# Gate matrices: half-row matmuls of neighbour tiles, in pairs of the two gates

## What was changed

For each output tile the neighbours' matmuls take only the 64 rows that hold weights (`LO` or `HI`). The order becomes: lower neighbour for gate 0 beside upper neighbour for gate 1; the full matmuls of both gates; upper neighbour for gate 0 beside lower neighbour for gate 1. Before the last of these groups TensorE waits for the first to be done (`a_halves`). The first and last tile of a band (`o` 0 and 4) have one neighbour only, so their half-row matmuls stand alone. Elsewhere several semaphores are merged into fewer (`pool_tables`, `late_copied`, `late_turned`, `late_tiles`, `mem_normed`, `mid_sums`), with their counts shifted.

```diff
-            mine = [(b, i) for b, (i, oo) in enumerate(BAND) if oo == o]
-            for g in range(2):
-                for m, (b, i) in enumerate(mine):
-                    last = nc.tensor.matmul(ps[4 + 2 * (t % 2) + g][:], gw[:, b, g], xc[:, 5 * grp + i],
-                                            start=m == 0, stop=m == len(mine) - 1)
+            full, low, high = ([(b, i) for b, (i, oo) in enumerate(BAND) if oo == o and i - o == e] for e in (0, 1, -1))
+            LO, HI, ALL = slice(0, 64), slice(64, P), slice(0, P)
+            first = [(rows_, b, i, g) for g in range(2) for rows_, part in ((LO, low), (HI, high))[g:g + 1] for b, i in part]
+            last_ = [(rows_, b, i, g) for g in range(2) for rows_, part in ((HI, high), (LO, low))[g:g + 1] for b, i in part]
+            middle = [(ALL, b, i, g) for g in range(2) for b, i in full]
+            seq = first + middle + last_
+            for m, (rows_, b, i, g) in enumerate(seq):
+                mine = [n_ for n_, e in enumerate(seq) if e[3] == g]
+                if m == len(first) + len(middle):
+                    pe.wait_ge(s("a_halves"), done(l) + t + 1)
+                last = nc.tensor.matmul(ps[4 + 2 * (t % 2) + g][:], gw[rows_, b, g], xc[rows_, 5 * grp + i],
+                                        start=m == mine[0], stop=m == mine[-1])
+                if m == len(first) - 1:
+                    last.then_inc(s("a_halves"), 1)
             last.then_inc(s("a_band"), 1)
```

More of the change, by code:

```diff
@@ L1058, in pool_dist @@
         nc.gpsimd.iota(distf[:], pattern=[[-4, P]], base=0, channel_multiplier=4,
-                       allow_small_or_imprecise_dtypes=True).then_inc(s("dist_iota"), 1)
+                       allow_small_or_imprecise_dtypes=True).then_inc(s("pool_tables"), 1)
     def dve_dist(dve):
-        dve.wait_ge(s("dist_iota"), 1)
+        dve.wait_ge(s("pool_tables"), 1)
         for n_, delta in enumerate(range(3, -4, -1)):
@@ L1100, in pe_rscol @@
                                     start=True, stop=True)
-        last.then_inc(s("rs_turned"), 1)
+        last.then_inc(s("mid_sums"), 1)
     def dve_rscol(dve):
-        dve.wait_ge(s("rs_turned"), 1)
-        nc.vector.tensor_copy(rscol[:, 0:4], ps[5][:, 0:4]).then_inc(s("rs_copied"), 1)
-        dve.wait_ge(s("rs_copied"), 1)
+        dve.wait_ge(s("mid_sums"), 2)
+        nc.vector.tensor_copy(rscol[:, 0:4], ps[5][:, 0:4]).then_inc(s("mem_normed"), 1)
+        dve.wait_ge(s("mem_normed"), 1)
     combos = [(h, i) for h in range(4) for i in range(4)]
@@ L1566, in dve_chunk_masks @@
         link(nc.vector.tensor_scalar(c64[:], i64[:], -1.0 / 64, None, ALU.add))
-        dve.wait_ge(s("token_numbers"), 3)
+        dve.wait_ge(s("pool_tables"), 4)
         link(nc.vector.tensor_tensor(mk[:, 0], srcf[:], tgtf[:], ALU.is_lt))
@@ L1584, in pool_tokens @@
         plink(nc.gpsimd.iota(srci[64:P], pattern=[[0, CH]], base=0, channel_multiplier=1))
[L1585 to L1590, removed]
+        nc.gpsimd.iota(tgti[:], pattern=[[1, CH]], base=0, channel_multiplier=0).then_inc(s("pool_tables"), 1)
+        pool.wait_ge(s("pool_tables"), 2)
+        nc.gpsimd.tensor_copy(srcf[:], srci[:]).then_inc(s("pool_tables"), 1)
+        pool.wait_ge(s("pool_tables"), 3)
+        nc.gpsimd.tensor_copy(tgtf[:], tgti[:]).then_inc(s("pool_tables"), 1)
+        pool.wait_ge(s("pool_tables"), 4)
     def both_halves(qs, fn):
@@ L1910, in pe_mem @@
     def pe_mem(pe):
-        pe.wait_ge(s("rs_copied"), 1)
-        for c in range(2):
-            pe.wait_ge(s("mem_normed"), c + 1)
+        pe.wait_ge(s("mem_normed"), 3)
         for t in range(ND):
@@ L1987, in pe_cross @@
             if h and i == 0:
-                pe.wait_ge(s("cx_pt"), 2 * h)
+                pe.wait_ge(s("late_copied"), 2 * h)
             for t in range(2):
                 last = nc.tensor.transpose(ps[6 + t][:, i * P:i * P + P], sx[:, n % 4, t * P:t * P + P], ident[:])
-            last.then_inc(s("cx_turned"), 1)
+            last.then_inc(s("late_turned"), 1)
             if i == 3:
-                pe.wait_ge(s("cx_pt"), 2 * h + 2)
+                pe.wait_ge(s("late_copied"), 2 * h + 2)
                 if h:
-                    pe.wait_ge(s("cx_y"), 2 * h)
+                    pe.wait_ge(s("late_tiles"), 2 * h)
                 for ct in range(2):
@@ L2000, in pe_cross @@
                 last.then_inc(s("cx_out"), 1)
-        pe.wait_ge(s("cx_y"), 8)
+        pe.wait_ge(s("late_tiles"), 8)
     def act_cross(act):
@@ L2010, in act_cross @@
                 h = n // 4 - 1
-                act.wait_ge(s("cx_turned"), 4 * h + 4)
+                act.wait_ge(s("late_turned"), 4 * h + 4)
                 if h:
@@ L2014, in act_cross @@
                 for t in range(2):
-                    act.activation(ptx[:, t], ps[6 + t][:], ACT.Copy).then_inc(s("cx_pt"), 1)
+                    act.activation(ptx[:, t], ps[6 + t][:], ACT.Copy).then_inc(s("late_copied"), 1)
         for t in range(ND):
-            act.wait_ge(s("cx_y"), t + 1)
+            act.wait_ge(s("late_tiles"), t + 1)
             act.activation(yh[:, t], qx[:, t], ACT.Copy).then_inc(acted, 1)
@@ L2023, in out_tiles @@
             for ct in range(2):
-                nc.vector.tensor_copy(qx[:, 2 * h + ct], ps[ct][:]).then_inc(s("cx_y"), 1)
+                nc.vector.tensor_copy(qx[:, 2 * h + ct], ps[ct][:]).then_inc(s("late_tiles"), 1)
         def top(n):
@@ L2028, in top @@
             if n >= 4:
-                dve.wait_ge(s("cx_turned"), n - 3)
+                dve.wait_ge(s("late_turned"), n - 3)
             link(nc.vector.tensor_reduce(stx[:, n % 4:n % 4 + 1], ps[4 + n % 2][:, 0:MEM], AX.X, ALU.max))
@@ L2149, in pe_final @@
                 if n_ >= 4:
-                    pe.wait_ge(s("out_copied"), n_ - 3)
+                    pe.wait_ge(s("late_copied"), 8 + n_ - 3)
                 if n_ < 2:
-                    pe.wait_ge(s("out_scaled"), 4 * half + 4)
+                    pe.wait_ge(s("late_tiles"), 8 + 4 * half + 4)
                 for k in range(4):
                     last = nc.tensor.transpose(ps[4 + n_ % 4][:, k * P:k * P + P], fo[:, 4 * half + k, c * P:c * P + P], ident[:])
-                last.then_inc(s("out_turned"), 1)
+                last.then_inc(s("late_turned"), 1)
     def dve_final(dve):
@@ L2160, in dve_final @@
             nc.vector.scalar_tensor_tensor(out=fo[:, t], in0=x[:, t], scalar=col(0, G_OUT + t), in1=rs[:],
-                                           op0=ALU.mult, op1=ALU.mult).then_inc(s("out_scaled"), 1)
+                                           op0=ALU.mult, op1=ALU.mult).then_inc(s("late_tiles"), 1)
     def act_final(act):
@@ L2165, in act_final @@
         for n_ in range(8):
-            act.wait_ge(s("out_turned"), n_ + 1)
-            nc.scalar.activation(xtok[:, n_ // 2, n_ % 2 * T:n_ % 2 * T + T], ps[4 + n_ % 4][:], ACT.Copy).then_inc(s("out_copied"), 1)
+            act.wait_ge(s("late_turned"), 16 + n_ + 1)
+            nc.scalar.activation(xtok[:, n_ // 2, n_ % 2 * T:n_ % 2 * T + T], ps[4 + n_ % 4][:], ACT.Copy).then_inc(s("late_copied"), 1)
     def sp_final(sp):
@@ L2171, in sp_final @@
         for c in range(4):
-            sp.wait_ge(s("out_copied"), 2 * c + 2)
+            sp.wait_ge(s("late_copied"), 8 + 2 * c + 2)
             sp.dma_start(o[:, c], xtok[:, c]).then_inc(s("out_stored"), 16)
```

## The computation

```python
xr = _causal_dwconv(xr, conv_w) + conv_b
xh = xr.reshape(b, s, A_HEADS, A_HEAD_DIM)          # 16 heads of 80
r = jax.nn.sigmoid(jnp.einsum("bshi,hij->bshj", xh, gate_a_w).reshape(b, s, D_RNN) + gate_a_b)
ig = jax.nn.sigmoid(jnp.einsum("bshi,hij->bshj", xh, gate_x_w).reshape(b, s, D_RNN) + gate_x_b)
log_a = -LRU_C * r.astype(jnp.float32) * jax.nn.softplus(-lam.astype(jnp.float32))
a = jnp.exp(log_a)
u = jnp.sqrt(-jnp.expm1(2.0 * log_a)) * (ig * xr).astype(jnp.float32)
_, hs = lax.associative_scan(_lru_combine, (a, u), axis=1)
```

## Where the time went without the edit

| what | value |
|---|---|
| time, median of 3 runs | 3677.74 us (3675.49 to 3683.1) |
| the profiled execution: its time, its span | 3676.37 us, 3674.2 us |
| TensorE busy with matmuls | 3536.7 us (96% of the span) |
| VectorE, ScalarE, GpSimd busy | 1827.8, 1145.6, 490.6 us |
| stretch of `pe_a` in layer 0 (93.0 to 138.4 us) | 45.4 us: TensorE busy 44.23, ScalarE 32.00, VectorE 26.15 |
| granted TensorE clock, the kernel; that stretch | 0.978; 1.00 |
| wait of TensorE in the gate projection behind it, for `wl` of line 417 | 5.3 us, once, in each of the two layers |

### One profiled run, no edit

How to read it: one execution, slowest core, us unless ns; L and a number is a source line. 1 busy time by engine, 2 the same in 40 slices (tenths; PEclk the granted TensorE clock), 3 DMA queues, 4 the chain that set the end, 5 groups by cost and what they waited for, 6 DMA issues and landing times. The chain is left out here.

```text
span 3674.2 us, 52665 instructions
## 1 busy us (share of the span) xinstructions
PE 3536.7 (96%) x21944; PEld 2888.8 (79%) x21944; DVE 1827.8 (50%) x2090; ACT 1145.6 (31%) x1325; POOL 490.6 (13%) x445
## 2 busy tenths in 40 slices
PE   7999999899999999999999999999999998999998
PEld 5578888778888888887578887887778996768886
DVE  7655244335244563346655244564786554455242
ACT  3632123222122232222632134233662222232222
POOL 1111011011011011010111013000241111111011
PEclk9999999889999999999999999999999998999998
DMA  3132323212322323223133323343321113313231
GB/s 124 60 96 92 102 93 97 69 58 94 101 92 92 103 92 103 92 95 107 60 96 95 100 92 104 103 132 95 95 73 60 38 44 130 103 46 103 92 103 58
DMA packets 313946, 329.07 MB, mean 90 GB/s; under 512 B 22819, under 2 KB 305446, under 8 KB 313255
## 3 DMA queue, kind: packets, MB, share of 16 engines
q1 hardware_dynamic: 306999, 302.87, 25.9%
q0 software_dynamic: 4464, 19.40, 1.6%
q10 hardware_dynamic: 2304, 4.20, 0.3%
HBM read 311.76 MB, written 14.68 MB: 89 GB/s over the span
## 5 line engine op out<-in xcount | busy, mean ns | idle before, releaser
L476 PE MATMUL ps<-xh,wh 128*128 128x512 f32 x2424 | 959.4, 396 | 24.4 <-DVE wl L417 21.0
L476 PE MATMUL ps<-xl,wh 128*128 128x512 f32 x2424 | 946.2, 390 | 0.0
L476 PE MATMUL ps<-xh,wl 128*128 128x512 f32 x2424 | 946.2, 390 | 0.0
L417 DVE TENSOR_TENSOR wl<-raw,wh 128x2048 fp32r<-128x2048 f32 (+2 forms) x287 | 642.6, 2240 | 457.4 <-ACT wh L412 456.8
L412 ACT ACTIVATE wh<-raw 128x2048 fp32r<-128x2048 f32 (+2 forms) x287 | 527.1, 1837 | 712.3 <-PE ps L476 678.2
L476 PEld LDWEIGHTS ps<-xh,wh 128*128 128x128 f32 x2424 | 457.0, 189 | 134.8 <-issue 36.2
L476 PEld LDWEIGHTS ps<-xl,wh 128*128 128x128 f32 x2424 | 457.2, 189 | 99.3 <-issue 5.8
L476 PEld LDWEIGHTS ps<-xh,wl 128*128 128x128 f32 x2424 | 456.8, 188 | 96.0
L476 PE MATMUL ps<-hh,wh 128*128 128x512 f32 x1280 | 498.3, 389 | 1.2 <-DVE wl L417 0.9
L476 PE MATMUL ps<-hl,wh 128*128 128x512 f32 x1280 | 497.9, 389 | 0.0
L476 PE MATMUL ps<-hh,wl 128*128 128x512 f32 x1280 | 497.9, 389 | 0.0
(11 more groups left out here) (403 smaller groups left out, 3660.4 us busy)
## 6 DMA issues: line engine op xcount, KB each, us to landing
raw<-in_mlp_w SPq DMA_DIRECT2D x128, 1024.0 KB, 5.2
raw<-in_ffn_w SPq DMA_DIRECT2D x32, 1024.0 KB, 5.3
raw<-in_w_in SPq DMA_DIRECT2D x31, 1024.0 KB, 5.3
raw<-in_a_w_in SPq DMA_DIRECT2D x20, 1024.0 KB, 5.0
raw<-in_c_w_in SPq DMA_DIRECT2D x12, 1024.0 KB, 5.1
raw<-in_a_w_out SPq DMA_DIRECT2D x16, 640.0 KB, 4.1
raw<-in_b_w_in SPq DMA_DIRECT2D x8, 1024.0 KB, 5.3
raw<-in_xa_wkv SPq DMA_DIRECT2D x8, 1024.0 KB, 5.6
```

The lines of the kernel that those rows point to most:

```text
L417: nc.vector.tensor_tensor(wl[:, p.slot(su), 0:n], raw[:, p.slot(su), 0:n], wh[:, p.slot(su), 0:n], ALU.subtract).then_inc(lower, 1)
L476: last = nc.tensor.matmul(banks[mt][:, 0:st.n], wt[at_, slot, k, mt * P:mt * P + P], ops[oi][at_, kk, 0:st.n], start=k == 0 and su == 0 an ...
```

## On the chip

The kernel needs nearly the same time, 0.29% less.

| | before | after |
|---|---|---|
| time, median of 9 runs each | 3676.2 us (3673.55 to 3683.1) | 3666.49 us (3663.27 to 3670.51) |
| ratio, 95% interval | | 0.9971 (0.9961 to 0.9981) |
| the profiled execution: span, granted clock | 3674.2 us, 0.978 | 3667.2 us, 0.976 |
| gate products, layer 0: first start to the next stage's first matmul | 93.10 to 138.75 us, 45.65 | 93.23 to 132.55 us, 39.32 |

The kernel became 0.29% faster, about 10.7 us (7.0 to 14.3 by the interval). 13.5 us were forecast.

The account below looks back on a forecast made before the run. The gate products were taken as bound by TensorE, with ScalarE's chain after the last sigmoid setting the end. TensorE's 14.5 us saving, partly limited by ScalarE, became 6.7 us a layer, 13.5 us in sum: 3664.2 us, between 3659.0 and 3672.0.

Parts of the forecast that it names:

- The main cause is the overlap: Gate products: two halves on different rows into different banks overlap, 1.06 us a pair against 1.73, saving 16 us in all.
- TensorE's saving: Gate products, both layers: 16 us from 24 pairs, less 1.6 us for 16 single halves, leaves some 14.5 us.
- what isn't hidden: Half-row passes in the gate products: about 0.1 us a pass is exposed, so a pair isn't half price (0.86).
- ScalarE and TensorE nearly balance: Gate sigmoids: ScalarE needs 7.7 us for two tiles, TensorE about 7.6 to 8, so little is lost.
- What follows the last sigmoid sets the end: After the gate products: last sigmoid about 6.7 us earlier in each layer, the 5.3 us wait after weight rounding stays.
- The way to the other side: Gate products: halves don't overlap beside full matmuls, 128 half-row passes pay 0.1 us each, giving 3690 us; slower had chance 0.04.

## Afterwards

### Why the prediction was right, and where a term was off

A plain float32 matmul leaves two passes in these traces, 0.429 us each in the gate products. The forecast was 3664.2 us, 13.5 us less, in a range of 3659.0 to 3672.0; measured were 3666.49 us and, later, 3664.73 us, 10.7 and 12.9 us less than the kernel before by the ratios.

- **The main cause is the overlap.** Two half-row matmuls on different 64 rows of TensorE's array run side by side. The forecast took it from another such pair in the trace before, whose two matmuls started within 0.01 us of each other. In the gate products eight half-row passes in pairs took 1.92 us, and 3.63 us once the order kept the two halves of the array apart; that kernel was 0.13% slower than the one before instead of 0.29% faster. The merged semaphores alone gave a ratio of 0.9999.
- **TensorE's saving was mis-sized, by two errors that nearly cancel**: forecast 14.5 us in both layers, before what ScalarE takes back; the gate products became 2 × (45.65 − 39.32) = 12.7 us shorter, waits included. The forecast had put 1.06 us on each of 12 pairs in a layer, and 0.1 us extra on each half that stands alone. The traces show another price: a pair takes as long as one full matmul, two passes of 0.429 us, and each change between full and half-row matmuls takes 0.195 us. A layer has 21 such changes, counted to the first matmul of the next stage, and 13 pairs, as two halves that were counted as single ran side by side (four passes in 1.06 us). That makes 13 × 0.858 − 21 × 0.195 = 7.1 us a layer, 14.1 in both. That the forecast came so near it is luck: it had two pairs too few, 1.7 us, and 6.4 us for what isn't hidden, where the 42 changes took 8.2. Two pairs that follow each other, at a tile boundary, pay one change going in and one coming out for both.
- **ScalarE and TensorE nearly balance**, as said, and it cost about what was forecast, 1 us in both layers. TensorE's waits for sigmoids grew by some 0.6 us a layer: before, 45.65 us less 104 passes leaves 1.0; after, from 107.69 to 110.22 and from 115.11 to 118.01 us, it took 2.53 and 2.90 us for what takes 1.91 elsewhere, 1.6 us more in all. That leaves 6.5 us of the 7.1, and 6.33 were measured. (The view of waits has 1.1 us after and 1.2 before, but from modelled ends.)
- **What follows the last sigmoid sets the end**, as said: the last sigmoid came 6.67 us earlier in layer 0 (forecast 6.7), the weight rounding behind it as well, and TensorE's wait for the split weights stayed at 5.1 us (5.3 before). The last sigmoid had waited 0.72 us for TensorE and now waits for nothing, so it gained a little more than TensorE did.
- **The way to the other side** was priced too high: 12.8 us for 128 half-row passes of 0.1 us each without overlap. The kernel without overlap was 4.8 us slower (1.1 to 8.1), and its gate products took 3.03 us more in a layer (48.68 for 45.65), as only the changes are paid, not each pass.
- **What the end shows of it varies.** In the profiled runs the lead is 13.68 us when the second gate layer is done and 7.0 us at the end. TensorE's granted clock between 2755 and 2800 us was 0.92 before and 0.79 after. The kernel with the old gate products and the merged semaphores had 0.73 there and fell 7.8 us behind the kernel before between 2355 and 3047 us, with no change of its time on average (a ratio of 0.9999), and a second trace of the kernel after had 0.73 as well, so the loss there is no wait that the half-row matmuls bring. The times point the same way: when the kernel after was timed again, runs with a mean granted clock of 0.978 or 0.979 took 3676.0 us with the kernel before (median of 8) and 3662.9 us with the kernel after (3), 13.2 us less; at 0.976 it was 3680.7 (8) and 3672.2 us (3), 8.5 us less. So both kernels have runs at a lower clock, and they are the longer ones; a mean doesn't say where the clock was lost. The intervals of the times (7.0 to 14.3 us, and 8.5 to 17.3) hold the 13.7 us of the traces; what brings the low stretch, and in how many runs of each kernel it comes, stays open.

### What to carry to other kernels

Where matmuls use at most 64 rows of the array, put the upper half of one beside the lower half of another that writes to another bank, as here: the second then took no time of its own (eight passes in 1.92 us, as four full ones). Count the changes between full and half-row matmuls and gather the halves, across the boundaries of the loop too, for each change costs here nearly half a pass. And follow the gain to what hangs on the stage's last result: here a chain on ScalarE, which was just short enough not to take it back.

### What the runs showed of the hardware

- **The two halves of the array ran past each other.** With both matmuls of a pair on the same 64 rows, the program order at a tile boundary was upper, upper, lower, lower; run strictly one after another in that order, at most one upper could stand beside a lower one. The trace shows all eight passes two and two in 1.92 us, so the lower halves started before the second upper one, which comes ahead of them in the program. The Trainium skill, "TensorE: Matmul & The Clock Gate", section "Part 3: Packing small matmuls — row/col tiling", states that matmuls start and end strictly in program order; this trace differs, and the measurement decides.
- **The price of a change.** Going from full to half-row matmuls or back took 0.195 us beyond the passes (1.91 us for four passes of 0.429 us). The Trainium skill, "TensorEngine Tiling (Array Packing)", section "Key Properties", says that changing the tiling mode, other than changing the tile, drains TensorE; the trace fits that, with 0.195 us each time.
- **A half-row matmul alone is no cheaper than a full one.** Two on the same rows, one after the other, took 1.91 us for their four passes, as did four full passes.
